# Differential attention with its softmax rows left unscaled, and the norm's root split over two rounds

## The chip, the cores and the metric

The kernel runs on one core of a Trainium2 chip. The metric is device time in microseconds (us) of one execution, the median of several runs.

## The reference, cut to what matters

The program is an encoder of two layers on two sequences, of 256 and 512 tokens. The change is in the first layer's attention with four heads. Each head has two softmax maps, subtracts the second times a learned number `lam`, multiplies the values, and normalises each output row of 128 numbers by its own mean square:

```python
def diff_attention(q, k, v, lam, sub_g, lam_init):
    ...
        s = jnp.einsum('bqhcd,bkhcd->bhcqk', qblk, kf) + bias[None, :, None]
        p = jax.nn.softmax(s, axis=-1)
        w = p[:, :, 0] - lam * p[:, :, 1]
        return jnp.einsum('bhqk,bkhe->bqhe', w, vf)
    ...
    out = rmsnorm(out, sub_g) * (1.0 - lam_init)
```

With e0, e1 the exponentials of a row and d0, d1 their sums, w is e0/d0 - lam e1/d1. The output row is then divided by the root of its mean square plus 1e-6.

## The kernel before, in words

Both sequences lie as 768 columns in six tiles of 128 tokens. Large matmuls are done as three products of a high and a low part of each operand. Each engine has its own program in order: TensorE (PE) multiplies, VectorE (DVE) and ScalarE (ACT) do the elementwise work, and semaphores join them.

Attention is woven into the large matmuls of the projections around it. A plan, `ATT_PLAN`, has 30 rounds, numbered j, and four turns. Each engine does its part of the plan's next step at fixed places between the large matmuls: rounds 0 to 13 and turn 0 beside the projection `av0` (PE L872), rounds 14 to 27 with turns 1 and 2 beside `outb0` (PE L906), and the rest beside `outa0` (PE L924). An iteration is a head and a tile, 24 in all, six to a head. In round j:

- PE computes the scores of iteration j (`a_scores`, L1134), transposes the difference of j-2 (`turn_diff`, L1144) and multiplies the values of j-3 (`a_values`, L1157), in this order.
- ACT copies the transposed difference of j-2 (`turned_diff`, L1573), takes the exponentials of j with their row sums `denom` (L1564), and squares the output of j-5 (L1581).
- DVE takes the output of j-4 out of PSUM (`taken`, L2188), adds the position bias of j (`biases`, L2167), and makes the difference of j-1 (`differences`, L2176 to L2181).

The output of `a_values` has one PSUM bank only, so that of one iteration waits until `taken` of the iteration before is done (semaphore `oa_taken`).

At rounds 11, 17, 23 and 29 a head is complete. DVE then does `rstd_chain` for its six tiles: three small operations on the sums of squares (L1974 to L1976), a wait for the square root by ACT (`root`, L1474), two more small operations, and six multiplications of the head's output (L2208), all at the end of that round. ACT's root stands at the end of its round. The square root and the exponential need different function tables, and each change of table is an instruction of its own, ACT_TABLE_LOAD. A `turn` is a transpose of the finished head by PE (L1024), its copy by ACT (L1480) and by DVE (L1986).

Other work of DVE between rounds is the low part of the weights (`w_lo`, L1783) and the residual (`x`, L2039), of ACT the weights' high part (L1337) and copies of the projection (L1390).

Of the kernel before, what the change touches and what calls it, by code (L numbers as in the profile page):

```python
# [19 lines left out]
ALU = mybir.AluOpType  # L20
AX = mybir.AxisListType

P = 128
# [75 lines left out]
def build(nc, w, outs):  # L99
# [7 lines left out]
    with ctx:  # L107
# [85 lines left out]
        in_range = own("in_range", [P, 24])  # L193
        rstd = own("rstd", [P, 24])
        gates_lo = at("gates_lo", FOLD, [P, KD, 4, C_HEADS])
        lam = own("lam", [P, 1])
        lam_in = at("lam_in", H + 36864 + 8192, [1, 4, A_QK])
        lam_s = own("lam_s", [1, 4])
        b_rows = at("b_rows", H + 36864, [DEPTH * MODT, P])
# [383 lines left out]
        for j in range(30):  # L583
            ATT_PLAN.append(("round", j))
            if j in (13, 19, 25, 29):
                ATT_PLAN.append(("turn", (13, 19, 25, 29).index(j)))
        N_GATE, N_STATE, N_VALUE, N_TURN = 14, len(STATE_GROUPS), len(B_ITERS) + 1, 7
        steps_at = {}

# [728 lines left out]
        def _(act):  # L1318
# [183 lines left out]
            def mix_even():  # L1502
# [82 lines left out]
                for kind, j in ATT_PLAN:  # L1585
                    if kind == "turn":
                        turned(B_HEADS + j, turned_hi[j], pair(2), v_cols[:, SUBG:SUBG + 1])
                    else:
                        if 2 <= j < n + 2:
                            turned_diff(j - 2)  # L1590
                        if j < n:
                            exponentials(j)
                        if 5 <= j < n + 5:
                            squares(j - 5)
                        if j >= 11 and (j - 11) % 6 == 0:
                            h = (j - 11) // 6
                            root(2 + h, slice(TILES * h, TILES * (h + 1)))
                    yield

            def mix_odd():  # L1600
# [160 lines left out]
        def _(dve):  # L1761
# [207 lines left out]

            def rstd_chain(n, inv, q=slice(None)):  # L1970


                tiny = 2.0 ** -40
                link(v.tensor_scalar(in_range[:, q], sum_sq[:, q], FLOAT_MAX * tiny, None, ALU.is_le))  # L1974
                link(v.tensor_scalar(rstd[:, q], sum_sq[:, q], FLOAT_MAX * tiny, inv, ALU.min, ALU.mult))
                v.tensor_scalar(rstd[:, q], rstd[:, q], EPS * tiny, None, ALU.add).then_inc(squares_in, 1)  # L1976
                dve.wait_ge(roots_out, n)
                link(v.reciprocal(rstd[:, q], rstd[:, q]))
                link(v.scalar_tensor_tensor(rstd[:, q], rstd[:, q], 2.0 ** -20, in_range[:, q], ALU.mult, ALU.mult))
# [91 lines left out]
            def mix_even():  # L2071
# [99 lines left out]
                def differences(it):  # L2171
                    t, h = ATT_ITERS[it]
                    n = T_ATT[t]
                    p0, p1 = (probs[it % 2][c][:, 0:n] for c in range(2))
                    dve.wait_ge(probs_ready, 2 * it + 2)
                    link(v.reciprocal(recip[:, it, :], denom[:, it, :]))  # L2176
                    link(v.tensor_scalar(recip[:, it, 1:2], recip[:, it, 1:2], lam[:, 0:1], None, ALU.mult))
                    link(v.tensor_scalar(p1, p1, recip[:, it, 1:2], None, ALU.mult))
                    if it >= 2:
                        dve.wait_ge(diff_t_full, it - 1)  # L2180
                    v.scalar_tensor_tensor(diff[it % 2][:, 0:n], p0, recip[:, it, 0:1], p1, ALU.mult, ALU.subtract  # L2181
                                           ).then_inc(diff_ready, 1)

                def taken(it):

                    t, h = ATT_ITERS[it]
                    dve.wait_ge(oa_full, it + 1)
                    v.tensor_scalar(o_a(t, h), bank[7][:, 0:A_V], 2.0 ** 66, -(2.0 ** 66),  # L2188
                                    ALU.min, ALU.max).then_inc(oa_taken, 1)

                n = len(ATT_ITERS)
                for kind, j in ATT_PLAN:
                    if kind == "turn":
                        turned_rest(B_HEADS + j, turned_lo[j], pair(2), v_cols[:, SUBG:SUBG + 1], turned_hi[j])
                    else:
                        if 4 <= j < n + 4:
                            taken(j - 4)
                        if j < n:
                            biases(j)
                        if 1 <= j < n + 1:  # L2200
                            differences(j - 1)
                        if j >= 11 and (j - 11) % 6 == 0:
                            h = (j - 11) // 6
                            dve.wait_ge(oa_squared, TILES * (h + 1))
                            rstd_chain(2 + h, 1.0 / A_V, slice(TILES * h, TILES * (h + 1)))
                            for t in range(TILES):
                                it = TILES * h + t
                                last = v.tensor_scalar(o_a(t, h), o_a(t, h), rstd[:, it:it + 1], None, ALU.mult)  # L2208
                            last.then_inc(mix_ready, 1)
                    yield  # L2210

# [153 lines left out]
            link(v.tensor_tensor_reduce(square_junk[1][:], x_rows[:, 1, :], x_rows[:, 1, :], 1.0, 0.0,  # L2365
                                        ALU.mult, ALU.add, sum_sq[:, 1:2]))
            dve.wait_ge(cols_full, 2)
            v.tensor_copy(lam[:], bank[2][:, 0:1])
            v.tensor_copy(v_cols[:], bank[2][:, 8:65])
            v.tensor_copy(b_cols[:], bank[2][:, 128:128 + DEPTH * MODT]).then_inc(cols_done, 1)  # L2370
            dve.wait_ge(cols_done, 1)
# [61 lines left out]
```

## Time and profile before

| | |
|---|---|
| three runs | 2058.48, 2064.96, 2065.75 us; median 2064.96 |
| the profiled execution | 2063.27 us, of which the span that the profile shows is 2061.5 |
| PE busy | 1968.2 us, 95% of the span |
| DVE busy | 1073.8 us, 52% |
| ACT busy | 627.6 us, 30% |
| the attention rounds | from 335 us of the span to 472 us |

Busy times are sums over the whole span. PE is busy nearly always, so what a change to DVE or ACT is worth depends on where PE stands still for them. In the rows below, a time in square brackets is how long the engine stood idle before the instruction, and behind the arrow what it waited for.

### The profile page before, as it was taken

The numbers are of one execution on the slowest core, as the hardware profiler recorded it, in microseconds if no ns is written. First come the engines' busy times: TensorE is split into PE (matmuls) and PEld (weight loads), VectorE is DVE, ScalarE is ACT, GpSimd is POOL, SyncE is SP. The second block draws the span as 40 slices with busy tenths as digits, with TensorE's granted clock in tenths as the row PEclk, the third lists the DMA queues.
The fourth block names the chain that finished last, engine by engine and source line by source line (L and its number), as shares of the span: only waits on it lengthen the run. The fifth ranks groups of instructions, "written<-read, shape, count | busy, mean of one in ns | idle before, by whom it ended". The sixth has DMA issues, their size and how long they took to land.

```text
span 2061.5 us, 28629 instructions
## 1 busy us (share of the span) xinstructions
PE 1968.2 (95%) x11849; PEld 1703.3 (83%) x11849; DVE 1073.8 (52%) x2062; ACT 627.6 (30%) x1157; POOL 77.5 (4%) x127
## 2 busy tenths in 40 slices
PE   5989999987999999999999999998999999999998
PEld 3878888766888888888888888887888888888887
DVE  5785336765798877852266444544552322222233
ACT  5254125643322112111244433443332112211223
POOL 2110000000011101100000000000000000000000
PEclk8989999999899999999999999999999999999999
DMA  9442102002254444532123110121122222222212
GB/s 351 148 122 79 42 22 93 22 26 88 65 160 144 149 137 139 149 91 62 54 69 114 41 42 22 41 103 52 52 62 65 66 64 62 62 62 62 62 57 77
DMA packets 210249, 174.14 MB, mean 84 GB/s; under 512 B 10320, under 2 KB 196792, under 8 KB 208584
## 3 DMA queue, kind: packets, MB, share of 16 engines
q1 hardware_dynamic: 197536, 117.67, 18.9%
q0 software_dynamic: 12288, 48.35, 7.2%
q10 hardware_dynamic: 296, 6.29, 0.8%
q8 instruction: 94, 1.54, 0.3%
q14 instruction: 35, 0.29, 0.0%
HBM read 162.85 MB, written 9.44 MB: 84 GB/s over the span
## 4 chain that ended last, share of the span: by engine, by line
PE 81%; DVE 9%; ACT 4%; issue 3%; DMA 2%; SPq 1%; ACTq 0%; DVEq 0%; POOLq 0%
PE bank L906 60%; PE bank L872 9%; PE bank L1212 2%; DVE early_acc L1810 1%; PE bank L942 1%; PE bank L924 1%; DVE w_lo L1783 1%; DMA early_raw<-in_w_mod_dram 1%; DVE hs_lo L1955 1%; DVE normed L1948 1%; SPq L655 1%; PE bank L1134 1%; PE bank L1157 1%; ACT w_hi L1337 1%; PE bank L1082 1%
## 5 line engine op out<-in xcount | busy, mean ns | idle before, releaser
L906 PE MATMUL bank<-hs_hi,w_hi 128*128 128x256 f32 x1600 | 414.1, 341 | 7.7 <-DVE hs_lo L1955 5.8
L906 PE MATMUL bank<-hs_hi,w_lo 128*128 128x256 f32 x1600 | 411.6, 339 | 0.0
L906 PE MATMUL bank<-hs_lo,w_hi 128*128 128x256 f32 x1600 | 407.8, 337 | 0.0
L1783 DVE TENSOR_TENSOR w_lo<-raw,w_hi 128x1024 fp32r<-128x1024 f32 (+3 forms) x194 | 238.3, 1233 | 237.8 <-ACT w_hi L1337 237.7
L906 PEld LDWEIGHTS bank<-hs_hi,w_hi 128*128 128x128 f32 x1600 | 299.5, 189 | 47.3 <-DVE hs_lo L1955 8.0
L906 PEld LDWEIGHTS bank<-hs_lo,w_hi 128*128 128x128 f32 x1600 | 302.2, 189 | 35.2
L906 PEld LDWEIGHTS bank<-hs_hi,w_lo 128*128 128x128 f32 x1600 | 301.6, 188 | 33.7
L1337 ACT ACTIVATE w_hi<-raw 128x1024 fp32r<-128x1024 f32 (+3 forms) x194 | 205.2, 1061 | 212.8 <-DMA raw<-in_ffn_w_down_dram 118.4
L872 PE MATMUL bank<-w_hi,hs_hi 128*128 128x256 f32 x672 | 213.1, 317 | 7.8 <-ACT z_bv L1390 7.4
L872 PE MATMUL bank<-w_lo,hs_hi 128*128 128x256 f32 x672 | 194.3, 289 | 0.0
L872 PE MATMUL bank<-w_hi,hs_lo 128*128 128x256 f32 x672 | 193.8, 288 | 0.0
L906 PE MATMUL bank<-act_hi,w_hi 128*128 128x256 f32 x704 | 181.0, 339 | 0.0
L906 PE MATMUL bank<-act_hi,w_lo 128*128 128x256 f32 x704 | 180.9, 339 | 0.0
L906 PE MATMUL bank<-act_lo,w_hi 128*128 128x256 f32 x704 | 178.8, 336 | 0.0
L2039 DVE SCALAR_TENSOR_TENSOR x<-bank,mod,x 128x256 f32<-128x256 f32 (+1 forms) x144 | 82.3, 613 | 183.9 <-PE bank L906 179.9
L872 PEld LDWEIGHTS bank<-w_hi,hs_hi 128*128 128x128 f32 x672 | 132.8, 198 | 19.7 <-issue 10.2
L906 PEld LDWEIGHTS bank<-act_hi,w_hi 128*128 128x128 f32 x704 | 132.2, 188 | 16.1
L906 PEld LDWEIGHTS bank<-act_lo,w_hi 128*128 128x128 f32 x704 | 132.7, 188 | 15.5
L906 PEld LDWEIGHTS bank<-act_hi,w_lo 128*128 128x128 f32 x704 | 132.3, 188 | 14.7
L1499 ACT ACTIVATE act_hi<-prod 128x768 fp32r<-128x768 f32 x44 | 37.3, 848 | 350.3 <-DVE prod L2065 338.5
L872 PEld LDWEIGHTS bank<-w_lo,hs_hi 128*128 128x128 f32 x672 | 132.9, 198 | 5.0 <-issue 3.8
L1810 DVE SCALAR_TENSOR_TENSOR late_acc<-late_raw,c_cols,late_acc 128x512 f32<-128x512 f32 x196 | 133.9, 748 | 2.5 <-DMA late_raw<-in_w_mod_dram 2.1
(326 smaller groups left out, 2371.4 us busy)
## 6 DMA issues: line engine op xcount, KB each, us to landing
raw<-in_ffn_w_gu_dram SPq DMA_DIRECT2D x176, 256.0 KB, 3.3
late_raw<-in_w_mod_dram POOLq DMA_DIRECT2D x56, 512.0 KB, 4.4
raw<-in_ffn_w_down_dram SPq DMA_DIRECT2D x64, 256.0 KB, 3.1
early_raw<-in_w_mod_dram POOLq DMA_DIRECT2D x24, 512.0 KB, 4.3
wide<-in_w_mod_dram SPq DMA_DIRECT2D x8, 1024.0 KB, 15.3
raw<-in_odd_w_in_dram SPq DMA_DIRECT2D x16, 512.0 KB, 4.4
raw<-in_even_w_in_dram SPq DMA_DIRECT2D x24, 256.0 KB, 4.8
x_kept<-x ACTq DMA_DIRECT2D x2, 3072.0 KB, 10.9
```

Source lines behind the costliest of these rows:

```text
L655: sp.dma_start(dst, src).then_inc(raw_loaded[u.raw], 16)
L872: last = mm(out, stationary[a], moving[b], start=(k == 0 and n == 0), stop=(k == K - 1 and n == 2))
L906: last = mm(pair(u.pair)[s], wk[a], seq(operand(o, k), s), start=(k == 0 and n == 0), stop=(k == u.ks - 1 and n == 2))
L924: last = mm(pair(u.pair)[s], wk[a], seq(operand(o, k), s), start=(k == 0 and n == 0), stop=(k == u.ks - 1 and n == 2))
L942: last = mm(wide_pair(u.pair)[s], wk[a], wide_seq((hs_hi, hs_lo)[o][:, k, :], s), start=(k == 0 and m == 0), stop=(k == KD - 1 and m == 2))
L1082: last = mm(bank[6][:, d * P:(d + 1) * P], k_e[c][rows, t * P:(t + 1) * P], q_e[c][rows, t * P:(t + 1) * P], start=True, stop=True)
L1212: last = mm(bank[7][:, 0:C_V + 1], weights[d][:, c:c + P], z_cv[:, h, i, :], start=(i == froms[0]), stop=(i == froms[-1]))
L1337: fn(hi, r, ACT.Copy).then_inc(hi_ready, 1)
L1499: fn(act_hi[:, j, :], prod[:], ACT.Copy).then_inc(act_hi_ready, 1)
L1783: v.tensor_tensor(lo, r, hi.bitcast(F32), ALU.subtract).then_inc(unit_split, 1)
L1810: ins = v.scalar_tensor_tensor(acc, mod_raw(m)[:, kk, :], c, acc, ALU.mult, ALU.add)
L2039: last = v.scalar_tensor_tensor(seq(x[:, f, :], s), pair(u.pair)[s], mod[l][:, gate + f, s:s + 1], seq(x[:, f, :], s), ALU.mult, ALU.add)
```

## The change

Three things are changed. The difference is made from the raw exponentials, as e0 + (-lam d0/d1) e1, so that the separate scaling of the second map is left out; the row comes out d0 times too large. The missing 1/d0 is put in later: twice into the sum of squares (two small multiplications for a head), and once into the six multiplications that apply the root. And the root is spread: DVE does the three operations ahead of the root in the old round (`rstd_front`), and the rest (`rstd_back` with the six multiplications) at the end of the next round; ACT does the root in that next round too, ahead of its exponentials. For the last head both stay in round 29. `lam` is stored negated, and the clamp in `taken` has wider bounds.

```diff
+        def root_round(j):
+            return {12: 0, 18: 1, 24: 2, 29: 3}.get(j)
...
 (ACT)
                         if 2 <= j < n + 2:
                             turned_diff(j - 2)
+                        if root_round(j) is not None:
+                            h = root_round(j)
+                            root(2 + h, slice(TILES * h, TILES * (h + 1)))
                         if j < n:
                             exponentials(j)
                         if 5 <= j < n + 5:
                             squares(j - 5)
-                        if j >= 11 and (j - 11) % 6 == 0:
-                            h = (j - 11) // 6
-                            root(2 + h, slice(TILES * h, TILES * (h + 1)))
...
 (DVE, differences)
-                    link(v.tensor_scalar(recip[:, it, 1:2], recip[:, it, 1:2], lam[:, 0:1], None, ALU.mult))
-                    link(v.tensor_scalar(p1, p1, recip[:, it, 1:2], None, ALU.mult))
+                    link(v.tensor_scalar(recip[:, it, 1:2], recip[:, it, 1:2], lam[:, 0:1], denom[:, it, 0:1], ALU.mult, ALU.mult))
                     if it >= 2:
                         dve.wait_ge(diff_t_full, it - 1)
-                    v.scalar_tensor_tensor(diff[it % 2][:, 0:n], p0, recip[:, it, 0:1], p1, ALU.mult, ALU.subtract
+                    v.scalar_tensor_tensor(diff[it % 2][:, 0:n], p1, recip[:, it, 1:2], p0, ALU.mult, ALU.add
...
 (DVE, the rounds)
                             dve.wait_ge(oa_squared, TILES * (h + 1))
-                            rstd_chain(2 + h, 1.0 / A_V, slice(TILES * h, TILES * (h + 1)))
+                            for _ in range(2):
+                                link(v.tensor_tensor(sum_sq[:, q], sum_sq[:, q], recip[:, q, 0], ALU.mult))
+                            rstd_front(2 + h, 1.0 / A_V, q)
+                        if root_round(j) is not None:
+                            h = root_round(j)
+                            rstd_back(2 + h, slice(TILES * h, TILES * (h + 1)))
                             for t in range(TILES):
                                 it = TILES * h + t
-                                last = v.tensor_scalar(o_a(t, h), o_a(t, h), rstd[:, it:it + 1], None, ALU.mult)
+                                last = v.tensor_scalar(o_a(t, h), o_a(t, h), rstd[:, it:it + 1], recip[:, it, 0:1], ALU.mult, ALU.mult)
                             last.then_inc(mix_ready, 1)
```

PE's instructions stand in the same order before and after. On DVE, here is the end of round 11 and the start of round 12 (the first head's norm) in the kernel before, from the scaling of the second map to the next `taken`:

```order
L2178 TENSOR_SCALAR probs_180<-probs_180,recip 128x512
L2181 SCALAR_TENSOR_TENSOR diff_177<-probs_179,recip,probs_180 128x512
L1974 TENSOR_SCALAR in_range<-sum_sq 128x6
L1975 TENSOR_SCALAR rstd<-sum_sq 128x6
L1976 TENSOR_SCALAR rstd<-rstd 128x6
L1978 RECIPROCAL rstd<-rstd 128x6
L1979 SCALAR_TENSOR_TENSOR rstd<-rstd,in_range 128x6
L2208 TENSOR_SCALAR z_a<-z_a,rstd 128x128 x6
L2188 TENSOR_SCALAR z_a<-bank 128x128
```

The same place on DVE after the change, from the difference of round 11 to the end of round 12 (rows of the bias that only hand over the row minimum are among them):

```order
L2192 SCALAR_TENSOR_TENSOR diff_177<-probs_180,recip,probs_179 128x512
L2218 TENSOR_TENSOR sum_sq<-sum_sq,recip 128x6 x2
L1983 TENSOR_SCALAR in_range<-sum_sq 128x6
L1984 TENSOR_SCALAR rstd<-sum_sq 128x6
L1985 TENSOR_SCALAR rstd<-rstd 128x6
L2199 TENSOR_SCALAR z_a<-bank 128x128
L2179 ISA biased_173,neg_max<-bank,band 128x256
L2179 ISA neg_max 128x1
L2179 ISA biased_174,neg_max<-bank,band 128x256
...
L2192 SCALAR_TENSOR_TENSOR diff_178<-probs_182,recip,probs_181 128x512
L1990 RECIPROCAL rstd<-rstd 128x6
L1991 SCALAR_TENSOR_TENSOR rstd<-rstd,in_range 128x6
L2225 TENSOR_SCALAR z_a<-z_a,rstd,recip 128x128 x6
```

The next `taken` (L2188 before, L2199 after) has moved ahead of the reciprocal and the six multiplications, which now stand behind the bias and the difference of round 12.

On ACT, the same place before (`probs_181` to `junk` are round 11, the copy `z_av` stands between the rounds):

```order
L1564 ACTIVATE probs_182,denom<-biased_176,neg_max 128x512
L1581 ACTIVATE junk,sum_sq<-z_a 128x128
L1474 ACT_TABLE_LOAD
L1474 ACTIVATE rstd<-rstd 128x6
L1390 ACTIVATE z_av<-bank 128x256
L1573 ACTIVATE diff_t_183<-bank 128x512
L1564 ACT_TABLE_LOAD
L1564 ACTIVATE probs_179,denom<-biased_173,neg_max 128x256
```

And after the change:

```order
L1569 ACTIVATE probs_182,denom<-biased_176,neg_max 128x512
L1586 ACTIVATE junk,sum_sq<-z_a 128x128
L1395 ACTIVATE z_av<-bank 128x256
L1578 ACTIVATE diff_t_183<-bank 128x512
L1479 ACT_TABLE_LOAD
L1479 ACTIVATE rstd<-rstd 128x6
L1569 ACT_TABLE_LOAD
L1569 ACTIVATE probs_179,denom<-biased_173,neg_max 128x256
```

The root and its table load have moved behind the copy of the transposed difference (`diff_t`); the number of table loads is the same.

## Rows read from the trace of the kernel before

**Rows 1.** PE's waits from 330 to 480 us: total us, times, longest.
```profile
PE bank L1157 <- DVE z_a L2188: 9.8, 6, 3.6
```

**Rows 2.** Busy us (x instructions) of PE, PEld, DVE, ACT, POOL; PE clock, DMA.
```profile
340.00:350.00 10.00, 10.00 (x75) 8.22 (x73) 5.85 (x23) 5.33 (x15) 0.00 (x0) 1.00 0.19 54
```

**Rows 3.** Timeline at rounds 11 and 12: start, us, engine, line, operation [idle before].
```profile
379.62 0.16 DVE L1974 TENSOR_SCALAR in_range<-sum_sq 128x6 f32<-128x6 f32 x1
379.65 1.28 ACT L1474 ACT_TABLE_LOAD   x1
379.82 0.17 DVE L1975 TENSOR_SCALAR rstd<-sum_sq 128x6 f32<-128x6 f32 x1
...
380.18 0.66 PE L1144 MATMUL bank<-ident,diff 128*128 128x128 f32 x4
380.94 0.21 ACT L1474 ACTIVATE rstd<-rstd 128x6 f32<-128x6 f32 x1
...
381.18 0.19 DVE L1978 RECIPROCAL rstd<-rstd 128x6 f32<-128x6 f32 x1 [0.98 <-ACT rstd L1474]
...
381.61 1.27 DVE L2208 TENSOR_SCALAR z_a<-z_a,rstd 128x128 f32<-128x128 f32 x6
382.79 0.29 DVE L2188 TENSOR_SCALAR z_a<-bank 128x128 f32<-128x128 f32 x1
...
383.22 1.59 PE L1157 MATMUL bank<-z_av,diff_t 128*128 128x128 f32 x8 [2.39 <-DVE z_a L2188]
```

**Rows 4.** PE alone by stretch: us, PE busy (x), granted clock, DMA.
```profile
383.20:387.20 4.00, 3.98 (x20) 0.57 0.02 4
...
415.50:419.50 4.00, 3.95 (x26) 1.00 0.00 0
...
448.00:452.20 4.20, 4.14 (x18) 0.59 0.02 4
```

**Rows 5.** The chain that ended last, behind rows 3: start, us, piece.
```profile
384.81 2.51 PE bank L872 x12
...
388.55 0.89 PE bank L1157 x8
389.44 1.44 PE bank L872 x12
```

**Rows 6.** DVE by group, 335 to 472 us: busy us, mean ns, idle before.
```profile
L2178 DVE TENSOR_SCALAR probs<-probs,recip 128x512 f32<-128x512 f32 x16 | 7.8, 488 | 0.6
L1783 DVE TENSOR_TENSOR w_lo<-raw,w_hi 128x512 fp32r<-128x512 f32 x11 | 7.4, 688 | 1.6 <-ACT w_hi L1337 1.6
```

**Rows 7.** DVE by group, an operation with two column operands: busy us, mean ns, idle.
```profile
L1916 DVE TENSOR_SCALAR normed<-scaled_x,gain,mod 128x512 f32<-128x512 f32 x8 | 4.3, 543 | 0.0
```

**Rows 8.** Timeline at rounds 17 to 19.
```profile
413.37 0.60 ACT L1573 ACTIVATE diff_t<-bank 128x512 f32<-128x512 f32 x1
...
415.55 1.13 PE L1157 MATMUL bank<-z_av,diff_t 128*128 128x128 f32 x8 [2.22 <-DVE z_a L2188]
...
418.81 1.14 DVE L2039 SCALAR_TENSOR_TENSOR x<-bank,mod,x 128x256 f32<-128x256 f32 x2 [1.09 <-PE bank L906]
...
420.29 1.13 PE L1157 MATMUL bank<-z_av,diff_t 128*128 128x128 f32 x8 [0.30 <-DVE z_a L2188]
```

**Rows 9.** Timeline at rounds 23 to 25.
```profile
443.40 0.16 DVE L1974 TENSOR_SCALAR in_range<-sum_sq 128x6 f32<-128x6 f32 x1
...
446.57 1.14 DVE L2039 SCALAR_TENSOR_TENSOR x<-bank,mod,x 128x256 f32<-128x256 f32 x2
...
448.06 1.57 PE L1157 MATMUL bank<-z_av,diff_t 128*128 128x128 f32 x8 [3.56 <-DVE z_a L2188]
...
453.14 1.06 PE L1157 MATMUL bank<-z_av,diff_t 128*128 128x128 f32 x8
```

**Rows 10.** Timeline at the last head, round 29.
```profile
466.64 1.27 DVE L2208 TENSOR_SCALAR z_a<-z_a,rstd 128x128 f32<-128x128 f32 x6
471.24 0.82 PE L1024 MATMUL bank<-ident,z_a 128*128 128x128 f32 x6
```

More of the change, by code:

```diff
@@ L195, in build @@
         gates_lo = at("gates_lo", FOLD, [P, KD, 4, C_HEADS])
-        lam = own("lam", [P, 1])
+        lam = own("minus_lam", [P, 1])
         lam_in = at("lam_in", H + 36864 + 8192, [1, 4, A_QK])
@@ L1970, in rstd_chain, with rstd_front @@
             def rstd_chain(n, inv, q=slice(None)):
+                rstd_front(n, inv, q)
+                rstd_back(n, q)
+            def rstd_front(n, inv, q):
                 tiny = 2.0 ** -40
@@ L1976, in rstd_chain, with rstd_back @@
                 v.tensor_scalar(rstd[:, q], rstd[:, q], EPS * tiny, None, ALU.add).then_inc(squares_in, 1)
+            def rstd_back(n, q):
                 dve.wait_ge(roots_out, n)
@@ L2187, in taken @@
                     dve.wait_ge(oa_full, it + 1)
-                    v.tensor_scalar(o_a(t, h), bank[7][:, 0:A_V], 2.0 ** 66, -(2.0 ** 66),
+                    v.tensor_scalar(o_a(t, h), bank[7][:, 0:A_V], 2.0 ** 76, -(2.0 ** 76),
                                     ALU.min, ALU.max).then_inc(oa_taken, 1)
@@ L2203, in mix_even @@
                             h = (j - 11) // 6
+                            q = slice(TILES * h, TILES * (h + 1))
                             dve.wait_ge(oa_squared, TILES * (h + 1))
-                            rstd_chain(2 + h, 1.0 / A_V, slice(TILES * h, TILES * (h + 1)))
+                            for _ in range(2):
[4 more added lines that the diff above has]
+                            rstd_back(2 + h, slice(TILES * h, TILES * (h + 1)))
                             for t in range(TILES):
                                 it = TILES * h + t
-                                last = v.tensor_scalar(o_a(t, h), o_a(t, h), rstd[:, it:it + 1], None, ALU.mult)
+                                last = v.tensor_scalar(o_a(t, h), o_a(t, h), rstd[:, it:it + 1], recip[:, it, 0:1], ALU.mult, ALU.mult)
                             last.then_inc(mix_ready, 1)
@@ L2367, in _ @@
             dve.wait_ge(cols_full, 2)
-            v.tensor_copy(lam[:], bank[2][:, 0:1])
+            v.tensor_scalar(lam[:], bank[2][:, 0:1], -1.0, None, ALU.mult)
             v.tensor_copy(v_cols[:], bank[2][:, 8:65])
```

## The prediction

> **What bounds the kernel now.** I read the page's first part, then the waits of PE in the attention stretch, then the timeline at each of them, then the granted clock. PE is busy 95% of the span, so the change can only pay where PE stands still for DVE or ACT. In the stretch of the rounds its largest wait is that of `a_values` for `taken`: six times, 9.8 us in all [rows 1]. Elsewhere the attention work is hidden: from 340 to 350 us PE is busy 10.00 of 10.00 us, while DVE is busy 5.85 [rows 2]. So the reader is to see a stage bound by PE with three holes in it, each at the end of a head.
>
> The first hole shows how they arise [rows 3]. DVE reaches the norm at 379.62 and is through with the part ahead of the root after three operations, 0.20 apart. The root waits on ACT behind a table load of 1.28, which ends ahead of 380.94. DVE stands 0.98 for it, does the two small operations and six multiplications, and only then, at 382.79, `taken`. PE is ready for `a_values` at 383.22 - 2.39 = 380.83 and starts 0.43 after `taken`. The second hole is 2.22 [rows 8], the third 3.56, where a residual stands between the multiplications and `taken` too [rows 9]. Together 8.17; the three other waits make up the rest of the 9.8 (0.30 of it in rows 8).
>
> A hole can cost more than itself. After the first and the third the granted clock was 0.57 and 0.59 of full speed for about 4 us, that is, mostly its lower level of 1.2 GHz; after the second it stayed at 1.00 [rows 4]. At the low level the eight `a_values` matmuls took 1.59 and the next twelve 2.51 [rows 3, 5], at full speed 0.89 and 1.44 [rows 5]: 1.77 lost. After the third the distance from one `a_values` to the next is 453.14 - 448.06 = 5.08. At the second place, at full speed, it is 420.29 - 0.30 - 415.55 = 4.44 [rows 8], with scores of about 0.63 in it that round 24 doesn't have; so I put it at 3.8 there, and 1.3 lost. All three holes with both low stretches are worth 8.17 + 1.77 + 1.3 = 11.2.
>
> **The change part by part.**
>
> *The scaling of the second map goes.* 24 operations, sixteen of them 512 wide at 0.488 [rows 6] and eight half as wide, at most 11.7 us of DVE. In the ordinary rounds PE covers them all [rows 2], so this alone pays nothing there; it counts in that DVE comes to the norm earlier. At the ends of heads the map is 512 wide: 0.53 earlier, 0.488 and the 0.04 that lie between one linked operation and the next (379.82 - 379.62 - 0.16, [rows 3]). Bounds: nothing, and the small waits at `taken` beside the three holes, 9.8 - 8.17 = 1.6. I take 0.2, since at least one of them stands behind other work. If PE's cover were gone some 10 us would be the gain.
>
> *Second column operand.* The trace has it at 128x512: 0.543 against 0.488 with one [rows 6, 7], so 0.055 more each. For the 24 small reciprocals this is hidden like the scaling; for the six multiplications of a head it makes 0.33, 1.27 becomes 1.60 from first to last.
>
> *Two more small multiplications at a head's end.* The trace has no such operation on 128x6. Below it could be covered fully, above it is the distance of the norm's own small operations, 0.20 [rows 3]. I take 0.20 each, 0.40. With the 0.47 saved (0.53 less 0.06) DVE reaches the next `taken` at 379.62 - 0.47 + 0.40 + 0.60 = 380.15, where it was 382.79. It is done ahead of PE's 380.83. The first hole closes.
>
> *The root one round later.* What is late next is the `taken` one round on, since `rstd_back` and six multiplications now stand ahead of it. First place: ACT copies the transposed difference once PE's transposes of 380.18 + 0.66 are done, at 380.87 to 381.47 (0.60, [rows 8]). Then 1.29 of table load up to the root [rows 3], 382.7; 0.24 to the reciprocal, 0.43 to the first multiplication, 1.54 for six at a distance of 0.257 ((382.79 - 381.61)/6 = 0.197 and 0.06): `taken` at 384.9. Meanwhile DVE does the bias and the difference of round 12: an ordinary round is nine instructions, at 5.85/23 each [rows 2] 2.3, less the scaling 1.8, so it is ready at about 382.0 and they lie beside ACT's work. PE comes to that `a_values` at 380.83 + 0.89 + 1.44 + 1.22 = 384.4, where 1.22 is scores and transposes (388.55 - 384.81 - 2.51, [rows 5]), about half each, and starts at 384.9 + 0.43 = 385.3. Before it was 388.55. Gain 3.2, with a new wait of about 0.9 in it.
>
> Second place: the hole closes too; with `a_values` at 413.33. ACT copies at 413.37 as before, the root comes at 415.27, `taken` could come at 417.5, but a residual is queued ahead of it on DVE (1.05 from its start to `taken`): 418.5, and PE starts at 418.95 where it was 420.29 [rows 8]. Gain 1.3.
>
> Third place: DVE is free of the front at 443.40 - 0.47 + 1.00 = 443.9, the residual takes 1.06, `taken` comes at 445.05 and `a_values` at 445.5 instead of 448.06 [rows 9]. A wait of 1.0 stays (PE is ready at 448.06 - 3.56 = 444.5). Next round: copy from 444.53, root at 446.4, multiplications to 448.6, a weight's low part 0.69 [rows 6], `taken` at 449.3, `a_values` at 449.7 instead of 453.14 [rows 9]. Gain 3.4, with the low stretch of the clock gone; PE is ready for it at 445.5 + 3.8 = 449.3, so a wait of 0.4 comes.
>
> Last head: front, root and back stay in one round, and 0.7 is added (two small ones, six longer ones). PE covers it: the multiplications began at 466.64 and PE came to its transposes only at 471.24 [rows 10]. If that cover were gone it would cost 0.7.
>
> *What is queued behind the new waits.* ACT's root with its table load, and then the load back, now stand ahead of the exponentials of rounds 12 and 18 (round 24 has none), so these start about 2 x 1.28 + 0.2 = 2.8 behind the copy. Their reader on DVE is the difference a round on, behind the `taken` just worked out, so they are not the last to come. The turns wait for the multiplications, now a round later, and stand a full round behind them. `lam` negated at the start is one small operation for another, ahead of everything here. PE's program, the DMAs and the queues are not touched.
>
> ScalarE's table loads are where a rule speaks against the change. Of a load the row shows 1.28, and the root started 1.29 after the load's start [rows 3]. The Trainium skill ("ScalarE: Activation LUTs", section "What ACT_TABLE_LOAD costs") gives 1283 ns for the load and about 1380 ns for a drain, 2.66 us a switch. The load agrees with this trace; the drain doesn't appear between load and root here. By the row the sum is the one below; by the skill's figure each root would come 1.38 later (an estimate from that page) and the gain be about 4 us.
>
> **Sum.** 3.2 + 1.3 + 3.4 + 0.2 = 8.1 us less. The profiled execution took 2063.27, so 2055.2. That execution lies 1.7 under the median of the three runs, 2064.96, and those lie 7.3 apart; I keep 2055. It is 0.4% to 0.5% less than these, and 0.5% (10.3 us) is about what a measurement of this kernel can tell from no change.
>
> **The rivals.**
>
> *All three holes close and no wait comes back* (ACT gets to the root earlier than I think, or PE arrives later): 11.2 + 0.2 = 11.4, 2051.9. For it speaks that each new wait is only about 1 us; against it that ACT's copy is tied to PE's transpose, so that the root cannot come before it.
>
> *The stall moves a round and stays long.* If each root comes as much as another table load (1.28) later than worked out, since something stands between load and root where ACT has just been at work, the three waits grow by 1.28 each: 2063.3 - 8.1 + 3.8 = 2059.0. If the waits also bring back two low stretches of the clock (3.1): 2062.1. Against the first speaks that load and root are 1.29 apart [rows 3], against the second that waits of 2.22 and 0.30 were followed by none [rows 4, 8]; for it, that those of 2.39 and 3.56 were. The drain of the Trainium skill's page named above (same section) would be the first of these.
>
> *Slower.* The place is the `taken` of rounds 13, 19 and 25, which now stands behind the root and the six multiplications. If ACT's other work (weights' high parts, copies) holds the root back, DVE stands in `rstd_back` with `taken` behind it and PE stands longer than before. It decides at 8.1/3 = 2.7 us of further delay a place; at 3.5 a place it is 2063.3 - 8.1 + 10.5 = 2065.7, and with two low stretches of the clock on top 2069. Against it: ACT is busy 5.33 us of 10 in these rounds [rows 2], and one such item is well below 2.7.
>
> *The change pays nothing* because PE's waits are taken up by the next wait at the turn, which is for ACT's and DVE's copies: 2063. Against it: that wait begins when PE's own transposes end, so it moves along with them.
>
> **How the numbers follow.** Forecast 0.54; all holes closed 0.22; stall moved 0.15 (0.04 of it for something between load and root, 0.11 for ACT's queue and the clock); nothing 0.05; slower 0.04. The range reaches from 2050 (the second case, with a run or two below the median) to 2061 (most of the third). Faster by over 0.5% is the second case and the edge of the first: 0.29. Slower by over 0.5% needs more than 2073: 0.03. The rest is the same: 0.68. So I forecast a gain that the bound just does not call faster.
>
> **What would show it.** Right: at the three places `a_values` starts straight behind PE's transposes or within 1.0 us; one round on there are waits of `a_values` for `taken` of 0.7 to 1.2; PE's waits for `taken` add up to about 5 us instead of 9.8; the granted clock is 1.00 where it was 0.57 and 0.59; DVE's busy time falls by some 9 us and PE's by about 3. Wrong: a wait of 2 us or more one round on, a low stretch of the clock that wasn't there, or more than 0.1 between ACT's table load and the root. The prediction fails most easily by the clock, since each stretch of 4 us at the low level is worth 1.3 to 1.8.

## The result and the profile after

| | before | after |
|---|---|---|
| first comparison, median of 6 and 6 runs | 2063.7 us (2058.48 to 2066.42) | 2051.6 us (2040.24 to 2054.22) |
| ratio, 95% interval | | 0.9931 [0.9902, 0.9960] |
| profiled execution: span | 2061.5 us | 2038.5 us |
| PE busy | 1968.2 us | 1945.3 us |
| DVE busy | 1073.8 us | 1067.7 us |
| `a_values` waiting for `taken`, attention rounds | 9.8 us | 5.4 us |

The kernel is 0.4% to 1.0% faster. The time lies in the predicted range. But the prediction gave most of its chance to a gain that a measurement would not tell from no change, and this gain can be told; and two repeats of the changed kernel, below, lie under the range.

In the changed kernel the lines of the program stand a little lower: `a_values` is L1162, `taken` L2199, ACT's copy of the transposed difference L1578, the root L1479, the six multiplications L2225, the residual L2051. First the waits of PE from 330 to 480 us, in the columns of [rows 1]:

```profile
PE bank L1162 <- DVE z_a L2199: 5.4, 6, 1.4
```

The timeline from the end of round 11 to `a_values` of round 13, which answers to [rows 3]; the start, the time, the engine, the instruction and the wait ahead of it:

```profile
379.49 0.36 DVE L2218 TENSOR_TENSOR sum_sq<-sum_sq,recip 128x6 f32<-128x6 f32 x2
...
379.88 0.17 DVE L1983 TENSOR_SCALAR in_range<-sum_sq 128x6 f32<-128x6 f32 x1
...
380.38 0.28 DVE L2199 TENSOR_SCALAR z_a<-bank 128x128 f32<-128x128 f32 x1
...
381.00 1.06 PE L1162 MATMUL bank<-z_av,diff_t 128*128 128x128 f32 x8
...
381.20 0.60 ACT L1578 ACTIVATE diff_t<-bank 128x512 f32<-128x512 f32 x1 [0.84 <-PE bank L1149]
...
381.81 1.28 ACT L1479 ACT_TABLE_LOAD   x1
...
383.11 0.21 ACT L1479 ACTIVATE rstd<-rstd 128x6 f32<-128x6 f32 x1
...
383.35 0.19 DVE L1990 RECIPROCAL rstd<-rstd 128x6 f32<-128x6 f32 x1 [0.77 <-ACT rstd L1479]
...
383.78 1.63 DVE L2225 TENSOR_SCALAR z_a<-z_a,rstd,recip 128x128 f32<-128x128 f32 x6
...
385.32 0.28 DVE L2199 TENSOR_SCALAR z_a<-bank 128x128 f32<-128x128 f32 x1
...
385.75 1.13 PE L1162 MATMUL bank<-z_av,diff_t 128*128 128x128 f32 x8 [1.05 <-DVE z_a L2199]
```

The reader is to see two things. At 380.38 `taken` of round 12 stands ahead of the root's second half, and the `a_values` at 381.00 has no bracket: the hole of 2.39 is closed. In round 13 `taken` stands at 385.32 behind the copy, the table load, the root and the six multiplications, and there is a new hole of 1.05. The root starts 383.11 - 381.81 = 1.30 after its load, so the drain of 1.38 that the Trainium skill gives ("ScalarE: Activation LUTs", section "What ACT_TABLE_LOAD costs") is not seen here either. Nor does it stand ahead of the load, which starts 0.01 behind the end of the copy (381.20 + 0.60 = 381.80).

The second and the third place, which answer to [rows 8, 9]:

```profile
413.43 1.63 DVE L2225 TENSOR_SCALAR z_a<-z_a,rstd,recip 128x128 f32<-128x128 f32 x6
414.98 1.14 DVE L2051 SCALAR_TENSOR_TENSOR x<-bank,mod,x 128x256 f32<-128x256 f32 x2
...
416.03 0.28 DVE L2199 TENSOR_SCALAR z_a<-bank 128x128 f32<-128x128 f32 x1
...
416.45 1.13 PE L1162 MATMUL bank<-z_av,diff_t 128*128 128x128 f32 x8 [1.44 <-DVE z_a L2199]
...
440.25 1.14 DVE L2051 SCALAR_TENSOR_TENSOR x<-bank,mod,x 128x256 f32<-128x256 f32 x2 [0.18 <-PE bank L911]
...
441.73 1.13 PE L1162 MATMUL bank<-z_av,diff_t 128*128 128x128 f32 x8 [1.09 <-DVE z_a L2199]
...
444.81 0.69 DVE L1788 TENSOR_TENSOR w_lo<-raw,w_hi 128x512 fp32r<-128x512 f32 x1
...
445.85 1.13 PE L1162 MATMUL bank<-z_av,diff_t 128*128 128x128 f32 x8 [0.43 <-DVE z_a L2199]
```

The waits are those of rounds 19, 24 and 25. At round 19 a residual stands between the multiplications and `taken`, at round 24 one ahead of `taken`, at round 25 a weight's low part. No wait reaches 1.5. PE's granted clock behind them, in the columns of [rows 4]:

```profile
386.00:390.00 4.00, 4.00 (x32) 1.00 0.10 30
416.50:420.50 4.00, 4.00 (x28) 1.00 0.03 5
...
445.90:450.00 4.10, 4.10 (x29) 1.00 0.00 0
```

The low stretches of [rows 4] are gone.

To size each place, the starts of `a_values` are compared between the places where it waits for nothing new. These are rounds 11, 17 and 23, and round 26, the last. First before, then after:

```profile
377.13 1.06 PE L1157 MATMUL bank<-z_av,diff_t 128*128 128x128 f32 x8
...
408.89 1.13 PE L1157 MATMUL bank<-z_av,diff_t 128*128 128x128 f32 x8
...
440.91 1.06 PE L1157 MATMUL bank<-z_av,diff_t 128*128 128x128 f32 x8
...
460.23 1.13 PE L1157 MATMUL bank<-z_av,diff_t 128*128 128x128 f32 x8 [1.20 <-DVE z_a L2188]
```
```profile
377.46 1.06 PE L1162 MATMUL bank<-z_av,diff_t 128*128 128x128 f32 x8
...
406.38 1.13 PE L1162 MATMUL bank<-z_av,diff_t 128*128 128x128 f32 x8
...
437.06 1.06 PE L1162 MATMUL bank<-z_av,diff_t 128*128 128x128 f32 x8
...
453.00 1.13 PE L1162 MATMUL bank<-z_av,diff_t 128*128 128x128 f32 x8 [1.20 <-DVE z_a L2199]
```

The stretch begins 0.59 later after the change. The chain of waits has the first 36 large matmuls of `av0` in one piece at 342.62 before and 343.21 after, and the first ones of `outa0`, which end the stretch, at 464.91 and 457.66. First before, then after:

```profile
342.62 4.31 PE bank L872 x36
...
464.91 6.49 PE bank L924 x36
```
```profile
343.21 4.31 PE bank L877 x36
...
457.66 6.49 PE bank L929 x36
```

So the gain is 377.13 - 377.46 + 0.59 = 0.26 ahead of the first place, 3.10 behind it, 4.44 behind the second and 7.82 behind the third. The places are worth 2.84, 1.34 and 3.38.

But the two profiled spans lie 23.0 apart. Where the other 15 are, the chain of waits shows: the last feed-forward is one piece of 3036 matmuls without a wait. First before, then after:

```profile
1508.66 536.63 PE bank L906 x3036
```
```profile
1495.72 526.55 PE bank L911 x3036
```

10.1 of it lie in matmuls that the change does not touch. Further, the projection behind `outa0` takes 9.11 from its first piece to its third before (515.12 to 524.23) and 6.23 after (507.85 to 514.08), 2.9; and 2.8 lie between there and the last layer's `out` projection at 1402.43 and 1389.47. (That is 0.6 too much, by which the stretch begins later.) The experiments had to tell whether these 15 belong to the change.

### The profile page after: what moved, and what is told of

Same layout as the page of the kernel before. It is cut to its first block, busy times and chain, and to the rows that moved or that the text cites. A ratio compares the mean times of both kernels' runs of the same rounds, so it can differ in the third digit from the quotient of the medians.

```text
span 2038.5 us, 28613 instructions
## 1 busy us (share of the span) xinstructions
PE 1945.3 (95%) x11849; PEld 1689.7 (83%) x11849; DVE 1067.7 (52%) x2046; ACT 626.8 (31%) x1157; POOL 77.6 (4%) x127
## 3 DMA queue, kind: packets, MB, share of 16 engines
q8 instruction: 94, 1.54, 0.3%
## 4 chain that ended last, share of the span: by engine, by line
PE 81%; DVE 9%; ACT 4%; issue 3%; DMA 2%; SPq 1%; ACTq 0%; DVEq 0%; POOLq 0%
PE bank L911 60%; PE bank L877 9%; PE bank L1217 2%; DVE early_acc L1815 1%; PE bank L929 1%; PE bank L947 1%; DVE w_lo L1788 1%; DMA early_raw<-in_w_mod_dram 1%; DVE hs_lo L1960 1%; PE bank L1139 1%; DVE normed L1953 1%; SPq L660 1%; PE bank L1162 1%; ACT w_hi L1342 1%; PE bank L1087 1%
## 5 line engine op out<-in xcount | busy, mean ns | idle before, releaser
L2051 DVE SCALAR_TENSOR_TENSOR x<-bank,mod,x 128x256 f32<-128x256 f32 (+1 forms) x144 | 82.2, 613 | 178.2 <-PE bank L911 174.1
L877 PEld LDWEIGHTS bank<-w_hi,hs_hi 128*128 128x128 f32 x672 | 130.1, 194 | 20.3 <-issue 10.3
## 6 DMA issues: line engine op xcount, KB each, us to landing
x_kept<-x ACTq DMA_DIRECT2D x2, 3072.0 KB, 10.9
```

Source lines behind the costliest of these rows:

```text
L877: last = mm(out, stationary[a], moving[b], start=(k == 0 and n == 0), stop=(k == K - 1 and n == 2))
L2051: last = v.scalar_tensor_tensor(seq(x[:, f, :], s), pair(u.pair)[s], mod[l][:, gate + f, s:s + 1], seq(x[:, f, :], s), ALU.mult, ALU.add)
```

## The experiments

**Theory.** The gain is that of `taken`, which no longer stands behind the root; it is 7 to 8 us, all of it in the attention stretch, and the rest of the first comparison is a difference between executions. **Rivals:** the unscaled rows pay (DVE has less to do); or the change also speeds up what follows. The first measure of the stretch below is the time from the first scores to the first matmul of `outa0`: 129.8 before (335.10 to 464.91), 122.0 after (335.70 to 457.66). It turned out to hold a clock effect at its start, so the later expectations count from the piece of 36 matmuls named above: 122.3 before, 114.4 after. The results below use this second measure, unless they say otherwise. (The first three of the expectations that give a stretch still use the first.)

**1. Both kernels again**, unchanged, and later the changed one a third time.

> The kernel before once more, for a second profile and more times. In the two profiles at hand the second feed-forward stage (from the start of its main run of matmuls to its end) took 536.6 us before and 526.6 after, though the change doesn't touch it. If that is a state that an execution of any kernel can be in, some runs of this kernel come out about 10 us lower (2050 to 2056) and the distance from the lowest to the highest of all its runs grows to some 14. If the change itself causes it, all its runs stay at 2058 to 2067 and its profile shows 536 again.

> The changed kernel once more. If the stage is a state of its own, the runs fall in two groups 10 us apart (about 2041 and 2052), and a profile of the upper group shows 536 in the second feed-forward stage and the same 122 us in the attention stretch (from the first scores of round 0 to the first matmul of the last projection) as the first profile. If the change causes it, the profile shows 527.

> The changed kernel once more, on the chip of this call. Theory that the change is worth the 7.9 us of its attention stretch and nothing else: 6 to 10 us under the kernel before, ratio 0.995 to 0.997. Rival, that the 12 us of the first comparison were the change's: ratio 0.993 to 0.9945. Stretch 114.4 in either case, and the last feed-forward's main piece at 526.5 or 536.6 whichever the execution has.

| | median us | before, run beside it | ratio, 95% | span | stretch | last piece |
|---|---|---|---|---|---|---|
| before again | 2054.40 | 2054.84 | 1.0008 [0.9989, 1.0027] | 2050.5 | 122.2 | 526.5 |
| after again | 2047.72 | 2054.84 | 0.9965 [0.9943, 0.9987] | 2042.0 | 114.4 | 526.5 |
| after, third | 2046.16 | 2056.62 | 0.9953 [0.9926, 0.9980] | 2039.2 | 114.4 | 526.5 |

The stretch comes back to 0.2 in each. The last feed-forward does not follow the kernel: the kernel before, run again, has the shorter one.

```profile
1507.31 526.54 PE bank L906 x3036
```

Nor does the projection behind `outa0`, which takes 9.10 in all three of these (6.23 to 9.11 over all profiled executions). With 12 runs of the changed kernel against 35 and 23 of the one before, the change is worth 7.1 and 10.5 us; in the first comparison it was 12.1. The 7.84 of the stretch are 0.38% of 2056, a ratio of 0.9962, which the second and third intervals hold and the first misses by 0.0002. The third alone does not rule out a larger gain, since its interval holds 0.9931 too. Outside the stretch and the last piece the spans have 1401.8 to 1403.4 left in the three traces with the root in its old place and 1397.5 to 1402.4 in the eight with it moved (those of the experiments below among them): these overlap, so a further one or two us there is not shown, and not ruled out.

The runs of the kernel before in the first comparison, all between 2058 and 2066, were high ones: in the later comparisons they reach from 2047 to 2071, with medians of 2054 to 2057. The expectation that the changed kernel's runs fall in two groups some 10 us apart was a miss: they spread from 2039.55 to 2059.72 with no gap above 4.1. So the two lengths of the last piece are not all that sets one run off from another.

**2. One part alone.** Both edits are shown against the changed kernel. Rows unscaled, with the norm's factors, but the root in its old place:

```diff
-            return {12: 0, 18: 1, 24: 2, 29: 3}.get(j)
+            return {11: 0, 17: 1, 23: 2, 29: 3}.get(j)
...
-                        if root_round(j) is not None:
-                            h = root_round(j)
-                            root(2 + h, slice(TILES * h, TILES * (h + 1)))
                         if j < n:
                             exponentials(j)
                         if 5 <= j < n + 5:
                             squares(j - 5)
+                        if root_round(j) is not None:
+                            h = root_round(j)
+                            root(2 + h, slice(TILES * h, TILES * (h + 1)))
```

> One part alone: rows left unscaled, with the root and all six multiplications back in the old round. If the root's place is what closes the holes (my theory), taken comes 0.26 later than before at each head's end (0.47 saved, 0.40 and 0.33 added), so the attention stretch stays at 129.8 us within 1, and the time at that of before within 2. If DVE's load of 10 us was what mattered, the stretch falls by 3 or more.

And the root spread, with the second map scaled as before (the cut leaves out the difference, the factor in the six multiplications, the clamp and the sign of `lam`, all as before):

```diff
-                    link(v.tensor_scalar(recip[:, it, 1:2], recip[:, it, 1:2], lam[:, 0:1], denom[:, it, 0:1], ALU.mult, ALU.mult))
+                    link(v.tensor_scalar(recip[:, it, 1:2], recip[:, it, 1:2], lam[:, 0:1], None, ALU.mult))
+                    link(v.tensor_scalar(p1, p1, recip[:, it, 1:2], None, ALU.mult))
...
-                            for _ in range(2):
-                                link(v.tensor_tensor(sum_sq[:, q], sum_sq[:, q], recip[:, q, 0], ALU.mult))
```

> The other part alone: the root spread over two rounds, with the second map scaled as before. By my theory the holes close but for 0.1 to 0.3, and the attention stretch falls from 129.8 to 122.0 to 124.0 us; that is 6 to 8 us of the time. If both parts are needed for it, it falls by less than 4.

| | median us | ratio, 95% | stretch | waits for `taken` |
|---|---|---|---|---|
| unscaled rows only | 2054.40 | 1.0016 [0.9990, 1.0043] | 123.0 | 10.9 |
| root spread only | 2046.59 | 0.9962 [0.9945, 0.9979] | 113.9 | 4.4 |

With the unscaled rows alone, PE's timeline at the three places is:

```profile
383.84 1.38 PE L1162 MATMUL bank<-z_av,diff_t 128*128 128x128 f32 x8 [2.74 <-DVE z_a L2199]
...
416.45 1.13 PE L1162 MATMUL bank<-z_av,diff_t 128*128 128x128 f32 x8 [2.58 <-DVE z_a L2199]
...
449.33 1.95 PE L1162 MATMUL bank<-z_av,diff_t 128*128 128x128 f32 x8 [3.91 <-DVE z_a L2199]
```

The three holes are there, each 0.35 longer than before: the 0.33 of the longer multiplications stand on the path. What DVE saves ahead of the root is not on it, as the expectation had it: at the first place DVE only stands longer for the root, 1.04 instead of 0.98. Ahead of the first place the unscaled rows do pay: `a_values` of round 11 starts 34.24 behind the start of the stretch here and 34.25 in the changed kernel, but 34.51 before and with the root alone. So the move of the root is the gain, and the unscaled rows, 0.27 gained and then up to three times 0.35 lost, cost 0.5 to 0.8 in the stretch either way (123.0 against 122.2, 114.4 against 113.9). In time the changed kernel and the root alone cannot be told apart. From the first scores the root alone takes 119.9, under the 122.0 to 124.0 that was expected, but 1.5 of its lead are the clock's, which leaves it 0.6 under: the first two groups of 12 large matmuls there took 1.62 and 1.63 instead of 2.60 and 1.63. Which of the two a run gets did not follow the kernel.

**3. The root made late.** In rounds 12, 18 and 24 a square root and an exponential of a constant column stand ahead of ACT's root. Nothing else changes.

```diff
+                            if h < 3:
+                                link(fn(dummy[:], ones[:, 0:1], ACT.Sqrt))
+                                link(fn(dummy[:], ones[:, 0:1], ACT.Exp))
                             root(2 + h, slice(TILES * h, TILES * (h + 1)))
```

> The changed kernel with a square root and an exponential of a dummy column ahead of the root in rounds 12, 18 and 24, so that two more table loads (2 x 1.28 us) and two tiny activations stand ahead of it, some 3.0 us a place. If the root's time sets PE's wait one round on, as the prediction has it, the attention stretch grows from 114.4 us by 3 x 2.6 to 3 x 3.2 and up to 3 more for low stretches of TensorE's clock: 122 to 127, so the whole gain of the change is gone. If PE's wait has another cause, the stretch stays within 1.5 of 114.4.

The stretch is 129.3, 14.8 over the changed kernel, above the 122 to 127 that were expected, and 7.0 over the kernel before. There is one run only, of 2066.54 beside a median of 2056.29 of the kernel before; its last piece was a long one of 536.63, so this time says little. The timeline at the first and the second place, ACT and PE:

```profile
379.98 1.28 ACT L1599 ACT_TABLE_LOAD   x1
...
381.49 1.28 ACT L1600 ACT_TABLE_LOAD   x1
...
383.00 1.28 ACT L1479 ACT_TABLE_LOAD   x1
...
386.94 2.04 PE L1162 MATMUL bank<-z_av,diff_t 128*128 128x128 f32 x8 [4.07 <-DVE z_a L2202]
...
422.19 2.04 PE L1162 MATMUL bank<-z_av,diff_t 128*128 128x128 f32 x8 [4.43 <-DVE z_a L2202]
```

The root comes 383.00 - 379.98 = 3.02 later, and PE's wait grows by 4.07 - 1.05 = 3.02 at the first place, 4.43 - 1.44 = 2.99 at the second and 3.47 - 0.43 = 3.04 at the third (457.23). So the root is on the path with nothing to spare, and the chain of copy, load, root, multiplications and `taken` is what sets these waits. That is 9.05 of the 14.8. The other 5.8 go with the clock, which falls behind each of the three. (What it misses of full speed in the four rows below adds up to 6.6 us, idle time included; this is an estimate.)

```profile
386.00:391.00 5.00, 4.06 (x21) 0.66 0.00 0
...
421.50:426.00 4.50, 3.81 (x15) 0.50 0.02 4
426.00:430.00 4.00, 4.00 (x22) 0.76 0.00 0
...
458.00:462.00 4.00, 4.00 (x18) 0.58 0.02 4
```

Behind the second it stays low for longer than in any stretch of [rows 4]. This is the slower rival of the prediction, made to happen: with 3 us of delay a place the stretch is longer than that of the kernel before.

**4. The rest of the wait taken away.** Since the wait is that of `taken` behind the second half of the norm, this half is put one step further back, behind `taken` of the following round (on the kernel with the root alone spread):

```diff
+                        if j in (13, 19, 25):
+                            h = root_round(j - 1)
+                            rstd_back(2 + h, slice(TILES * h, TILES * (h + 1)))
+                            for t in range(TILES):
+                                it = TILES * h + t
+                                last = v.tensor_scalar(o_a(t, h), o_a(t, h), rstd[:, it:it + 1], None, ALU.mult)
+                            last.then_inc(mix_ready, 1)
...
-                        if root_round(j) is not None:
-                            h = root_round(j)
+                        if j == 29:
+                            h = 3
```

> The root spread and the second map scaled as before, and the part behind the root with its six multiplications moved on once more, right behind the next round's taken (rounds 13, 19, 25). PE's waits of 0.68, 1.07 and 0.37 one round on should go, and the attention stretch fall from 113.9 us to 111.5 to 112.2, that of the time some 2 us more than with the root spread alone. If the six multiplications only move the wait on to the turn, which comes right behind these rounds, it stays at 113.9 or grows.

Two waits were then left at residuals, so in one kernel DVE does its attention step ahead of the residual in all units of `outb0`, in another at round 24 only:

```diff
-                        if take and slot == n - 1 and not extra:
+                        if take and slot == n - 1 and not extra and u.name != "outb0":
                             take(u)
...
+                        if take and slot == n - 1 and not extra and u.name == "outb0":
+                            take(u)
```

> The same, and beside the projection of the second half DVE does its attention step ahead of the residual where it was behind it. The wait of 1.08 at round 24, where a residual stands ahead of taken, should go; the stretch falls to 110 to 111.2 us. If PE needs the bank that the residual frees, or the residual only gets late for the last projection, it stays or grows by up to 1.

> The kernel with the root spread and the rest of the norm behind the next round's taken (taken_first), and in addition, at round 24 alone, DVE does its attention step ahead of the residual that stood in front of it. Stretch from the first piece of av0 behind the first scores to the first matmul of outa0, by the chain of waits: 111.9 in taken_first. Theory that the wait of 1.09 left at round 24 is due to the residual alone: that wait of a_values goes, PE's waits for taken fall from 2.6 to about 1.5, the stretch to between 110.6 and 111.2. Rival, that the wait only moves: taken of round 25 then stands behind the difference, the residual and a weight's low part and is late by as much, the waits stay at 2.3 or more and the stretch within 0.3 of 111.9. The whole time: 1 us less than taken_first at most, which the scatter of runs will not show.

| | median us | before, run beside it | ratio, 95% | stretch | waits for `taken` |
|---|---|---|---|---|---|
| `taken` first | 2049.26 | 2056.29 | 0.9947 [0.9915, 0.9979] | 111.9 | 2.6 |
| and residuals last, all of `outb0` | 2051.95 | 2056.29 | 0.9987 [0.9960, 1.0013] | 115.3 | 4.0 |
| and the one residual of round 24 last | 2043.15 | 2056.62 | 0.9945 [0.9921, 0.9970] | 111.4 | 2.0 |

In the first, PE's waits at rounds 13 and 25 (0.68 and 0.37 with the root alone) are gone, that of round 19 falls from 1.07 to 0.30, and that of round 24 stays at 1.09: the stretch falls by 2.0 from the root alone. Moving all the residuals was a miss: it makes new waits elsewhere and the stretch is longer than that of the change. At the last iteration `taken` stands behind a residual and a weight's low part, and the wait of 1.17 becomes 2.24:

```profile
448.33 1.13 DVE L2053 SCALAR_TENSOR_TENSOR x<-bank,mod,x 128x256 f32<-128x256 f32 x2
449.38 0.68 DVE L1788 TENSOR_TENSOR w_lo<-raw,w_hi 128x512 fp32r<-128x512 f32 x1
449.98 0.28 DVE L2202 TENSOR_SCALAR z_a<-bank 128x128 f32<-128x128 f32 x1
...
450.41 1.35 PE L1162 MATMUL bank<-z_av,diff_t 128*128 128x128 f32 x8 [2.24 <-DVE z_a L2202]
```

Moving the one residual came out between the two theories. First `taken` first, then with that residual moved, PE at rounds 24 and 25 (in the first, round 25 has no wait):

```profile
435.10 1.13 PE L1162 MATMUL bank<-z_av,diff_t 128*128 128x128 f32 x8 [1.09 <-DVE z_a L2200]
```
```profile
439.95 1.12 PE L1162 MATMUL bank<-z_av,diff_t 128*128 128x128 f32 x8
...
444.15 1.13 PE L1162 MATMUL bank<-z_av,diff_t 128*128 128x128 f32 x8 [0.56 <-DVE z_a L2202]
```

The wait of 1.09 goes, and half of it comes back a round later. There `taken` stands behind a low part that had stood 0.64 for its high part by ACT; the residual ahead of it was done by then, so it is not the residual that this wait is for. The stretch falls by 0.5. These two kernels are the shortest in the stretch, 2.5 and 3.0 under the changed one, and each is faster than before. Their intervals and those of the changed kernel overlap, so that they beat it is shown in the stretch and not in the time.

## Why the prediction was partly right

**What bounds the kernel, and the mechanism: right.** The root alone carries the gain, its delay goes into PE's wait one to one, and the gain is where it was said to be.

**The terms of the gain: right to 0.4 us each.**

| term | predicted | measured |
|---|---|---|
| first place | 3.2 | 2.84 |
| second place | 1.3 | 1.34 |
| third place | 3.4 | 3.38 |
| ahead of them | 0.2 | 0.26 |
| sum | 8.1 | 7.8 |

The two small multiplications take 379.88 - 379.49 = 0.39 (said: 0.40), the six longer ones 1.63 (1.60), `taken` starts 385.32 - 383.78 = 1.54 behind the first of them (1.54). The new waits at rounds 13 and 25 are 1.05 and 0.43 (0.9 and 0.4), the one left at round 24 1.09 (1.0); that of round 19, 1.44, is in the start said for it: 418.95, and it came at 416.45 + 3.10 - 0.59 = 418.96 when the gain ahead of it is put back. The waits for `taken` add up to 5.4 (about 5), no stretch of the clock is low. Of the signs, the waits of 0.7 to 1.2 one round on hold at the first place only; the second has 1.44, the third 0.43.

The 0.2 ahead of the places is right by luck. It was bounded by the small waits for `taken`, and those stay (0.16 and 1.20 before, 0.15 and 1.20 after); the gain comes in ordinary rounds, where the trace shows no such wait (`a_values` of round 9 starts 27.40 behind the stretch's start before and 27.21 after).

DVE's busy time fell by 6.1, not by some 9. From 335 to 480 us the scaling's 10.6 are gone, but 1.5 come back in the 24 small factors with a second column, which the 9 had left out, 1.4 in the longer and 1.3 in the new operations of the norm. PE's fell by 1.7 and 2.9 between traces with equal last pieces (1952.5 before, 1950.8 and 1949.6 after), where about 3 were said.

**The step that failed: the bound in "Sum", and the chances that "How the numbers follow" puts on it.** It read: "It is 0.4% to 0.5% less than these, and 0.5% (10.3 us) is about what a measurement of this kernel can tell from no change." On this stand 0.68 for no change that can be told and 0.29 for faster. No row gave the 0.5%; what stood beside it were three runs 7.3 apart. The interval of the first comparison is 0.3% to each side, and those of 12 runs 0.2% to 0.3%. So the 0.4% that the sum had right are told from no change in all three comparisons (0.9931, 0.9965 and 0.9953, each with its interval under 1).

**The sum's base was off as well.** It read: "That execution lies 1.7 under the median of the three runs, 2064.96, and those lie 7.3 apart; I keep 2055." Three runs were taken for the level of the kernel. In the three later comparisons the kernel before stands at 2054.84, 2056.29 and 2056.62, and the execution whose trace was read was a long one: its last feed-forward took 536.6 where the repeat took 526.5. By the sum and this level the changed kernel would be at 2056 - 8 = 2048, and it came to 2047.72 and 2046.16. Both lie under the range's lower end of 2050.

So the first comparison held, beside the 7.84 of the stretch, some 4 us that the stretch does not show (12.1 - 7.84). That its 2051.6 lies inside the range, and next to the 2051.9 of the rival in which all holes close, is luck and not that rival's mechanism. Why it gave 12.1 stays open. Its six runs of the kernel before were all at 2058.48 or above, as were only 31 of the 93 later ones, so six in a row are hardly chance alone. The later comparisons ran on three different chips; on which one the first ran is not on record.

**The rivals.** That no wait comes back was not so: 5.4 us of waiting remain. Nothing stands between load and root, so the stall that moves and stays long did not come. A delay of 3.0 a place, made by hand, is over the 2.7 at which the slower rival decides, and by the stretch it is slower, most of it by the clock. The unscaled rows bring the 0.2 that was put on them, but over the whole stretch they are a loss of 0.5 to 0.8; the prediction had their longer multiplications in the sum, but did not set the one against the other.

**What stays open.** Why the last feed-forward takes 526.5 in some executions and 536.6 or more in others. It was a long one in the first trace of before, in the late root, with `taken` first, and with all residuals last (538.15), and the short one in the other seven traces. The long ones came with the root in its old place and with it moved, so it does not go with this change. The granted clock is 1.00 either way.

## What to carry to other kernels

An operation that waits for another engine is to be placed behind what a third engine waits for, not only where its input is ready: the root cost PE three holes because `taken` stood behind it in DVE's order, and moving it by a round, without making anything cheaper, gave the whole gain (8.4 us of the stretch alone, 7.8 together with the unscaled rows). Work taken off an engine that is covered paid next to nothing (0.27), and a few tenths added where it is on the path cost as much as they are long. And the time of one traced execution is not the kernel's: before a gain of less than 1% is put on it, look which of its long, unbroken stretches come back in a second trace.

## What the runs showed of the hardware

The same 3036 matmuls, with PE busy all the time, take 526.5 us in seven traces, 536.6 in three and 538.2 in one. By group, from 1600 to 1700 us, busy and mean ns of one, first before and then after (first comparison):

```profile
L906 PE MATMUL bank<-act_hi,w_lo 128*128 128x512 f32 x64 | 25.8, 403 | 0.0
```
```profile
L911 PE MATMUL bank<-act_hi,w_lo 128*128 128x512 f32 x64 | 25.0, 391 | 0.0
```

Of the groups of `act`, this one differs most, by 3%. The two others that are 512 wide have 398 and 395 ns before and 391 after, and those 256 wide 278 to 284 before and 280 after; the whole piece is 1.9% longer. The granted clock is 1.00 in both, and no wait and no other row shows why.

And the clock after a wait of PE: behind 4.07 and 4.43 it was 0.66 and 0.50, behind 3.56 and 2.39 0.59 and 0.57, behind 2.22 in the kernel before 1.00, behind 1.44 and less in the attention rounds 1.00. The length of the wait alone does not decide it: behind the 2.24 of the last iteration with all residuals last it was 0.60 (450.4 to 454.4 us), behind the 2.58 at the second place with unscaled rows alone 1.00 (416.4 to 420.4). What does is not shown here.
